# Reordering the opening of a fused decoder layer: packed constants, modulation products placed between the first norms, and a different order of q units

**Trace summary.** How to read it: one execution, slowest core, us unless ns; L and a number is a source line. 1 busy time by engine, 2 the same in 40 slices (tenths; PEclk the granted TensorE clock), 3 DMA queues, 4 the chain that set the end, 5 groups by cost and what they waited for, 6 DMA issues and landing times.

```text
span 1441.8 us, 28294 instructions; the slowest of 8 cores (1427.0 to 1441.8 us)
## 1 busy us (share of the span) xinstructions
PE 1267.0 (88%) x8997; PEld 722.2 (50%) x8997; DVE 782.7 (54%) x1721; ACT 655.8 (45%) x1489; POOL 89.3 (6%) x169
## 2 busy tenths in 40 slices
PE   0497889999899999988899899999879889969997
PEld 0264545555465545555566455554555555535442
DVE  1236875225566535788622656644548832556644
ACT  2514665114755554466511654453336631455522
POOL 0000000000110000000000001000100000011000
PEclk9998999999999999999999999999989999989999
DMA  9746365764498577731465455555993238548563
GB/s 186 132 99 113 64 117 109 117 115 91 86 168 150 93 157 156 181 67 23 89 114 95 86 107 97 89 101 106 184 211 68 51 64 145 90 91 131 102 109 108
DMA packets 39471, 160.85 MB, mean 112 GB/s; under 512 B 8928, under 2 KB 12128, under 8 KB 31200
## 3 DMA queue, kind: packets, MB, share of 16 engines
q0 software_dynamic: 29648, 127.97, 52.8%
q1 hardware_dynamic: 9680, 31.07, 6.6%
HBM read 277.03 MB, written 13.89 MB: 202 GB/s over the span
## 4 chain that ended last, share of the span: by engine, by line
PE 40%; DVE 26%; issue 12%; DMA 10%; ACT 9%; DVEq 2%; ACTq 0%; SPq 0%; POOL 0%; POOLq 0%
PE ps L458 29%; PE ps L819 7%; DVE B_sb L1495 5%; DVE C_sb L1490 5%; DVE mneg L1344 4%; DVE xl L1341 4%; ACT ge L1081 4%; DMA arena<-ckT 2%; DMA x<-xin 2%; DMA ring<-wmg_t 2%; ACT hT L883 2%; DMA xl<-xin 1%; ACT sg L855 1%; DVE arena L1502 1%; DMA ring<-wadaT_t 1%
## 5 line engine op out<-in xcount | busy, mean ns | idle before, releaser
L458 PE MATMUL ps<-hT,ring 128*128 128x512 bf16 (+2 forms) x4544 | 761.2, 325 | 47.9 <-ACT hT L883 15.1
L458 PEld LDWEIGHTS ps<-hT,ring 128*128 128x128 bf16 x4544 | 414.2, 99 | 370.2 <-issue 113.8
L819 PE MATMUL ps<-ring,arena 128*128 128x512 bf16 x748 | 166.1, 382 | 3.7 <-DMA ring<-wdn_t 2.7
L1447 DVE TENSOR_TENSOR C_sb<-ps,sg 128x512 bf16<-128x512 f32 (+2 forms) x96 | 51.5, 536 | 170.7 <-PE ps L458 168.6
L1081 ACT ACTIVATE ge<-B_sb 128x512 bf16<-128x512 bf16 (+2 forms) x132 | 66.7, 505 | 169.0 <-DVE B_sb L1495 169.0
L1046 ACT ACTIVATE sg<-ps 128x512 bf16<-128x512 f32 (+2 forms) x96 | 45.1, 473 | 194.0 <-PE ps L458 140.6
L458 PE MATMUL ps<-arena,ring 128*128 128x512 bf16 (+2 forms) x768 | 125.8, 317 | 0.0
L1502 DVE TENSOR_TENSOR arena<-ps,ge 128x512 bf16<-128x512 f32 (+2 forms) x132 | 70.8, 536 | 100.3 <-ACT ge L1081 99.4
L819 PEld LDWEIGHTS ps<-ring,arena 128*128 128x128 bf16 x748 | 72.8, 98 | 91.0 <-issue 7.9
L974 ACT ACTIVATE sg<-xl,mneg 128x256 bf16<-128x256 f32 (+1 forms) x256 | 106.9, 490 | 13.8 <-DVE mneg L1350 13.6
L992 ACT ACTIVATE xn<-ps 128x1024 bf16<-128x1024 bf16 x60 | 61.4, 1024 | 72.9 <-PE ps L648 72.8
(11 more groups left out here) (140 smaller groups left out, 1117.1 us busy)
## 6 DMA issues: line engine op xcount, KB each, us to landing
ring<-wup_t POOLq DMA_DIRECT2D x66, 512.0 KB, 7.3
ring<-wmg_t POOLq DMA_DIRECT2D x24, 1024.0 KB, 9.9
ring<-wcv_t POOLq DMA_DIRECT2D x24, 768.0 KB, 8.4
ring<-wdn_t POOLq DMA_DIRECT2D x12, 1024.0 KB, 8.6
x<-xin SPq DMA_DIRECT2D x17, 512.0 KB, 25.6
y<-x SPq DMA_DIRECT2D x17, 512.0 KB, 5.7
ring<-wadaT_t POOLq DMA_DIRECT2D x8, 1024.0 KB, 13.4
ring<-wq_t POOLq DMA_DIRECT2D x6, 1024.0 KB, 10.8
```

The source lines that it names most:

```text
L458: ins = e.matmul(ps[:, b, 0:n], lhsT=lhs(kc), rhs=rhs(kc), start=(kc == 0), stop=(kc == 7))
L819: ins = e.matmul(ps[:, tt, 0:512], lhsT=AR[:, jf, tt * 128:(tt + 1) * 128], rhs=wv[:, jf - a, :], start=(jf == 0), stop=(jf == NJF - 1))
```

**Old kernel.**

| | before |
|---|---|
| median of 3 runs, us | 1444.03 |
| lowest and highest, us | 1443.04, 1577.87 |
| the profiled execution, its own time, us | 1443.29 |
| its span on the slowest core (core 4), us | 1441.8 |
| spans of the 8 cores, us | 1427.0 to 1441.8 |
| PE busy, share of the span | 1267.0 us, 88% |
| VectorE / ScalarE busy | 54% / 45% |
| matmuls of 128x512 in the projections (line 458), mean | 325 ns |
| chain that ended last: PE / VectorE / issue / DMA / ScalarE | 40 / 26 / 12 / 10 / 9% |

**Computes.**

```python
mod = jax.nn.silu(c) @ w_ada + b_ada
sh1, sc1, g1, sh2, sc2, g2 = [m[:, None, :] for m in jnp.split(mod, 6, axis=-1)]
h = _rmsnorm(x, norm1_g) * (1.0 + sc1) + sh1
proj = h @ w_in
b_gate, c_gate, xa, q, k, v, ga, gb = jnp.split(proj, cuts, axis=-1)
```

**Patch.** The eight constant tensors beside the states and the identity become two: `set` (what the opening needs: c, vecA, sinks, row, qsc) is loaded first, `late` (base, vecB, bs, blk) after the states. Tiles 4 and 5 of x are loaded only after the third modulation product, and the states and `late` only after q unit 3 of the first group. TensorE runs the first modulation product after two transposes instead of after three. ScalarE takes the squares and the scaling of tiles 4 and 5 after q units 0 and 2 instead of ahead of the q stage. In the first chunk all eight q units of the first group come ahead of those of the second group, and the late tiles' transposes stand after units 4 and 6. VectorE copies the sample states after the v stage.

```diff
-    for block in ([("q", j) for j in range(4)], [("q", j) for j in range(4, 8)], [("k", h) for h in range(4)]):
+    qs = [("q", j) for j in range(8)]
+    for block in (([qs] if ci == 0 else [qs[0:4], qs[4:8]]) + [[("k", h) for h in range(4)]]):
         for gi in ((1, 0) if ci == LAST else (0, 1)):
             units += [b + (gi,) for b in block]
...
-        elif i in (1, 2):
+        elif i in (0, 2):
+            out.append(("lsq", group_tiles(0, 1)[i // 2], 0))
+        elif i in (4, 6):
             out.append(between.pop(0))
...
-            for tt in range(3):
-                norm_T(1, 0, tt)
-            for u in range(4):
+            norm_T(1, 0, 0)
+            norm_T(1, 0, 1)
+            ada_T(0, 0)
+            norm_T(1, 0, 2)
+            for u in range(1, 4):
                 ada_T(u, u % 2)
             norm_T(1, 0, 3)
...
+                    if kind_ == "lsq":
+                        norm_sq(1, 0, j)
+                        norm_xn(1, 0, j)
+                        continue
...
-            for tt in range(6):
+            for tt in range(4):
                 norm_sq(1, 0, tt)
                 norm_xn(1, 0, tt)
-                if tt == 3:
-                    for t2 in range(4):
-                        norm_out(1, 0, t2)
+            for tt in range(4):
+                norm_out(1, 0, tt)
...
-            e.wait_ge(S["d_stc"], 16)
-            e.tensor_copy(out=ues[:, :, :, 0:2], in_=stc_sb.rearrange("p (j s r) -> p j s r", j=8, r=2)).then_inc(
-                S["dve_set"], tick("dve_set", "ues"))
-            e.wait_ge(S["d_stf"], 16)
-            e.tensor_copy(out=aes[:, :, :, 0:2], in_=stf_sb.rearrange("p (j s r) -> p j s r", j=NJF, r=2)).then_inc(
-                S["dve_set"], tick("dve_set", "aes"))
             for ci in range(NCH):
                 qk_stage(ci)
                 v_stage(ci)
+                if ci == 0:
+                    sample_states()
                 conv_stage(ci)
...
-            e.dma_start(out=c_f[:], in_=cT_d).then_inc(S["d_c"], 16)
-            e.dma_start(out=vecA[:], in_=vecA_d).then_inc(S["d_vecA"], 16)
-            e.dma_start(out=sinks[:], in_=sink16_d).then_inc(S["d_sink"], 16)
-            e.dma_start(out=row[:], in_=row_d).then_inc(S["d_row"], 16)
-            e.dma_start(out=qsc[:], in_=qsc_d).then_inc(S["d_qsc"], 16)
-            for tt in range(6):
+            e.dma_start(out=set_sb[:], in_=set_d).then_inc(S["d_set"], 16)
+            for tt in range(4):
                 load_x(0, tt)
+            e.wait_ge(S["pe_ada"], at("pe_ada", "T", 2))
+            for tt in range(4, 6):
+                load_x(0, tt)
+            e.wait_ge(S["pe_qk"], at("pe_qk", 0, "q", 3, 0))
             e.dma_start(out=stc_sb, in_=stc_d).then_inc(S["d_stc"], 16)
             e.dma_start(out=stf_sb, in_=stf_d).then_inc(S["d_stf"], 16)
-            e.dma_start(out=base[:], in_=base_d).then_inc(S["d_base"], 16)
-            e.dma_start(out=vecB[:], in_=vecB_d).then_inc(S["d_vecB"], 16)
-            e.dma_start(out=blk[:], in_=blk_d).then_inc(S["d_bs"], 16)
-            e.dma_start(out=bs[:], in_=bs_d).then_inc(S["d_bs"], 16)
+            e.dma_start(out=late_sb[:], in_=late_d).then_inc(S["d_late"], 16)
             e.wait_ge(S["pe_qk"], at("pe_qk", 0, "k", 3, 1))
```

More of the change, by code:

```diff
@@ L255 @@
 SEMS = (["d_w%d" % i for i in range(NW)] + ["d_x%d" % i for i in range(6)] + ["d_y%d" % i for i in range(6)] +
-        ["d_xl0", "d_xl1", "d_id", "d_c", "d_vecA", "d_vecB", "d_sink", "d_stc", "d_stf", "d_base", "d_bs", "d_row", "d_qsc", "d_fg", "d_gb1", "d_gb2",
+        ["d_xl0", "d_xl1", "d_id", "d_set", "d_stc", "d_stf", "d_late", "d_fg", "d_gb1", "d_gb2",
          "d_okc", "d_ovc", "d_vc", "d_kc", "d_ok", "d_ov", "d_oc", "d_of",
@@ L276, in build @@
     xin = din("xin", [TT_ALL, D])
-    cT_d = din("cT", [128, 256])
+    set_d = din("set", [128, 369])
+    late_d = din("late", [128, 474])
     stc_d = din("stc", [128, 256])
@@ L282, in build @@
     ckT_d = din("ckT", [128, 16, 2, 128])
[L283 to L290, removed]
     ident_d = din("ident", [128, 128])
@@ L333, in build @@
         ring = sb("ring", [128, RING], BF16)
[L334 to L338, removed]
         nsink16 = sb("nsink16", [128, 16], F32)
@@ L346, in build @@
         ses = sb("ses", [128, 16], F32)
-        blk = sb("blk_sb", [128, 16], F32)
         o_sb = [sb("o_sb%d" % i, [128, 1024], BF16) for i in range(2)]
@@ L372, in build @@
         ident_b = sb("ident_b", [128, 128], BF16)
-        vecA = sb("vecA_sb", [128, 72], F32)
-        vecB = sb("vecB_sb", [128, 66], F32)
-        c_f = sb("c_f", [128, 256], F32)
+        set_sb = sb("set_sb", [128, 369], F32)
+        late_sb = sb("late_sb", [128, 474], F32)
         scT = sb("scT", [128, 8, 32], BF16)
@@ L378, in build @@
         scS = sb("scS", [128, 8, 128], BF16)
+        c_f, vecA, sinks = set_sb[:, 0:256], set_sb[:, 256:328], set_sb[:, 328:360]
+        row, qsc = set_sb[:, 360:361], set_sb[:, 361:369]
+        base, vecB, bs, blk = late_sb[:, 0:256], late_sb[:, 256:322], late_sb[:, 322:458], late_sb[:, 458:474]
         t1s = [C_sb[i].bitcast(BF16)[:, 0:512] for i in range(2)]
@@ L908, in qk_stage @@
                         if ci == 0 and kind_ == "q" and j == 0 and gi == 0:
-                            e.wait_ge(S["d_qsc"], 16)
+                            e.wait_ge(S["d_set"], 16)
                         if kind_ == "q" and kind == "s":
@@ L1063, in up_evac @@
                 if ci == 0 and jf == 0 and gi == 0:
-                    e.wait_ge(S["d_vecB"], 16)
+                    e.wait_ge(S["d_late"], 16)
                 if (jf, gi) in FFN_SAME_BUF:
@@ L1115, in down_stage @@
                         norm_sq(3, ci, tt)
-            e.wait_ge(S["d_c"], 16)
+            e.wait_ge(S["d_set"], 16)
             e.activation(out=scT[:].rearrange("p k c -> p (k c)"), in_=c_f[:], func=AF.Silu).then_inc(S["act_set"], tick("act_set", "scT"))
-            for tt in range(6):
+            for tt in range(4):
                 norm_sq(1, 0, tt)
                 norm_xn(1, 0, tt)
-                if tt == 3:
-                    for t2 in range(4):
-                        norm_out(1, 0, t2)
+            for tt in range(4):
+                norm_out(1, 0, tt)
             for ci in range(NCH):
@@ L1177, in ada_T @@
                 if u == 0:
-                    e.wait_ge(S["d_vecA"], 16)
+                    e.wait_ge(S["d_set"], 16)
                 e.tensor_tensor(out=modT[:, 4 * u:4 * u + 4, :], in0=ps[:, b, 0:128].rearrange("p (c s) -> p c s", s=32)[:, :, 0:17],
@@ L1253, in qk_stage, with sample_states @@
                     final_y(ci - 1, fins.pop())
+            def sample_states():
+                e.wait_ge(S["d_stc"], 16)
+                e.tensor_copy(out=ues[:, :, :, 0:2], in_=stc_sb.rearrange("p (j s r) -> p j s r", j=8, r=2)).then_inc(
+                    S["dve_set"], tick("dve_set", "ues"))
+                e.wait_ge(S["d_stf"], 16)
+                e.tensor_copy(out=aes[:, :, :, 0:2], in_=stf_sb.rearrange("p (j s r) -> p j s r", j=NJF, r=2)).then_inc(
+                    S["dve_set"], tick("dve_set", "aes"))
             def v_stage(ci):
@@ L1277, in sample_logits @@
                 if bi == 0:
-                    e.wait_ge(S["d_bs"], 32)
-                    e.wait_ge(S["d_row"], 16)
+                    e.wait_ge(S["d_late"], 16)
+                    e.wait_ge(S["d_set"], 16)
                 ns = min(16, 3 * bi + 3) - 3 * bi
@@ L1329, in softmax @@
                 if ci == 0 and qb == 0 and hk == 0:
-                    e.wait_ge(S["d_base"], 16)
+                    e.wait_ge(S["d_late"], 16)
                 if hk >= 2 or qb > 0:
@@ L1547, in dve_program @@
             e.memset(vsb[:, :, :, 64:65], 1.0).then_inc(S["dve_set"], tick("dve_set", "ones"))
-            e.wait_ge(S["d_sink"], 16)
+            e.wait_ge(S["d_set"], 16)
             e.tensor_scalar(out=nsink16[:], in0=sink16, scalar1=-1.0, scalar2=None, op0=ALU.mult).then_inc(
                 S["dve_set"], tick("dve_set", "nsink"))
-            e.wait_ge(S["d_row"], 16)
+            e.wait_ge(S["d_set"], 16)
             e.tensor_scalar(out=nsinkr[:], in0=row[:, 0:1], scalar1=-1.0, scalar2=None, op0=ALU.mult).then_inc(
@@ L1724, in _prep_shared @@
     W = w_in.reshape(8, 128, 6656)
-    sh = {}
+    sh, small = {}, {}
     w_ada = np.asarray(inp["w_ada"][0], f).reshape(8, 128, 6, 1024)
@@ L1749, in _prep_shared @@
     colsA += [np.asarray(inp["conv_w"][0], f).reshape(24, 128)]
-    sh["vecA"] = np.ascontiguousarray(np.concatenate(colsA, axis=0).T)
-    sh["vecB"] = np.ascontiguousarray(np.asarray(inp["ffn_conv_w"][0], f).reshape(66, 128).T)
+    small["vecA"] = np.ascontiguousarray(np.concatenate(colsA, axis=0).T)
+    small["vecB"] = np.ascontiguousarray(np.asarray(inp["ffn_conv_w"][0], f).reshape(66, 128).T)
     sh["gb"] = np.ascontiguousarray(np.broadcast_to(
@@ L1755, in _prep_shared @@
     sh["ident"] = np.eye(128, dtype=f)
```

(19 more changed lines are left out.)

**Predicted.** TensorE was taken to bound the span from the first q unit on, with waits for data ahead of it. q 17 us earlier, less 1 us of waits, nets 16: 1444 to 1428 us, 8 in 10 between 1419 and 1438.

**After the run.** Change in run time: -0.91%.

| | before | after |
|---|---|---|
| median of 5 runs, us | 1444.03 | 1429.23 |
| lowest run, us | 1442.24 | 1427.72 |
| profiled execution, its own time, us | 1443.29 | 1427.72 |
| its span on the slowest core, us | 1441.8 (core 4) | 1426.2 (core 6) |
| spans of the 8 cores, us | 1427.0 to 1441.8 | 1411.6 to 1426.2 |

The ratio is 0.9909, 95% interval 0.9882 to 0.9936: 0.9% less time. This ratio and the later ones leave disturbed executions out, and the medians do not: the executions that count here have means of 1443.1 and 1430.0 us, 13.1 us apart, where the medians differ by 14.8. The constants that became two transfers were nine tensors, not eight: c, vecA, sinks, row and qsc in `set`, base, vecB, bs and blk in `late`.

What follows compares the result with a forecast made beforehand.

Steps and rivals of the forecast that it cites:

- Small transfers pay for their place, not for their bytes, and x comes early without them: Opening loads: half-kilobyte row needs 12.9 us for queueing; without four small transfers, x tiles 0 and 1 arrive during modulation loads.
- The fourth modulation load goes out near 21 us: Opening: fourth load issued when the first modulation product is done, near 21 us instead of 42.5; loads' median landing 19.2 us.
- It lands 15 us later, at 36: Fourth modulation load, behind the second and third: given 15 us from issue where it took 10.7, landing at 36 instead of 53.2.
- The tail from landing to the first q product stays 8.3 us: From the fourth modulation load's landing to first q product: same 8.3 us, so q starts near 44.5 instead of 61.5.
- If the second x tile comes as late as 26 us, the load goes out near 30 and the gain is about 12: Lower bound, opening: second x tile at 26 us, fourth modulation load out near 30, gain about 12 less 1 us.
- The q order and the late squares cost 1 us: q stage: new q order and late tiles' squares cost about 1 us of waits inside a full TensorE stretch.
- The gain is carried to the end: Whole kernel: the opening's 17 us, less 1 us of waits, counted as a net 16 us of kernel time.
- the rival by which x still lands near 29 us: Opening: x behind weights, fourth load only some 3 us earlier; late states and constants cost attention 5 us: 1446; no separate chance.

**Why the prediction was right, and which term was mis-sized.**

The main cause: in the kernel before, four small constant loads (vecA, sinks, row, qsc) stood between the first load and the x tiles on SyncE's queue, beside three modulation loads of 1 MB each on GpSimd's. Where both queues have work they pass one packet each in turn (104 against 104 from 10 to 15 us), whatever the packet holds, so row (0.5 KB) landed at 15.3 us, qsc (4 KB) at 22.3 and x 0 (512 KB) only at 29.9 us. (vecA and sinks, issued before the weights, landed at 5.0 and 6.3 us; they cost above all the place of x ahead of the weights.) With the packed load x 0 is issued ahead of the weights with nothing small in front, and came at 7 us. Packing those constants alone, on the kernel before, moved the first q product from 60.7 to 50.6 us (median of the cores) and the time from 1441.2 to 1431.1 us, ratio 0.9935. Splitting the packed load again in the changed kernel gave 1438.8 us (0.9982 of the kernel before), and adding four loads of 0.5 KB behind it 1439.0 (0.9993).

Point by point:

- **Small transfers pay for their place, not for their bytes, and x comes early without them.** Right: x 0 is squared from 6.9 us where it was 29.2. The prediction gave this wholly to the place in the queue. (The eleven transfers that it counted in flight beside the first x tile and the modulation loads leave out the five other x tiles.) A part is the moment of issue: with SyncE held until the packed load had landed, so that x went out at 3.6 us behind the weights but with nothing small in front, x 0 was squared from 18.3 us and q started 4.2 us later than with x issued at 1.5.
- **The fourth modulation load goes out near 21 us.** Right: 20.0 on the slowest core, 20.5 in the median, though two of its parts offset each other. It took the median landing of three loads, 19.2 us after issue, for the first; that one landed 16.0 us after its issue, at 18.2, and its product with the next issue, for which nothing was allowed, took the other 1.8 us.
- **It lands 15 us later, at 36.** This is the step that missed, a term too small: it took 19.4 us and landed at 39.4. The prediction had the second and third load ahead of it, but gave their rest too little time: the x tiles, now early, had 43.2% of the DMA engines from 3 to 20 us, and at 20 us only 1.60 of the 3.2 MB ahead of the fourth load had moved. An estimate: the other 1.6 MB and the fourth load's 1.05 MB take 17 us at the 158 GB/s that GpSimd's queue had from 20 to 39.4 us (3.06 MB in 19.4 us). The remaining 2 to 3 us would go to the next load, wq 0, issued at 28.4 us, of which some 0.4 MB moved in that stretch; no run shows that apart. With x 4, x 5, the states and the late constants loaded right behind x 3 again, 1.7 MB more, the fourth product started 2.7 us later still. The picture behind the term was wrong in part too: it let the landing follow the issue. With three transposes put back ahead of the first product the load was issued at 26.4 instead of 20.5 us, and q started at 47.5 instead of 47.3. From 20 to 40 us the DMA engines are busy all the time (share 1.00), and the landing is set by what they still have to carry. So placing the first product earlier on TensorE, through which the prediction reached its 21 us, brought nothing that the q start shows.
- **The tail from landing to the first q product stays 8.3 us.** Nearly: 39.4 to 48.0 is 8.6. q started at 47.3 us on core 4 where 44.5 was forecast and 61.5 had been; the gain there was 14.2 us, not 17.
- **If the second x tile comes as late as 26 us, the load goes out near 30 and the gain is about 12.** The kernel that holds x back until the packed load has landed met the condition: x 1 was squared from 26.1 us and the load went out at 31.6. Its first q product came at 51.5, 9.2 us earlier than before.
- **The q order and the late squares cost 1 us.** A term too large: they cost nothing to be seen: the median gain of the cores was 13.2 us at the first q product and 13.3 us at the end of q and k, and TensorE was busy for 29.99 of the first 30.5 us.
- **The gain is carried to the end.** Right: between 12.8 and 14.3 us at each of the points read up to the end of the span. The sample states and late constants, now loaded later, landed 3.5 to 5.2 us after their issue at 57 to 59 us, and are first read at 88.7 and 89.3 us; no engine is seen waiting for them.

In the sum, 17 less 1 was forecast, 13 to 14 less 0 was measured at the core level, and 13.1 us by the ratio of 0.9909; the medians went from 1444.03 to 1429.23 us where 1428 stood. The two small misses, 3 us and 1 us, went opposite ways. That the forecast came as near as it did is partly owed to this. Of the rival by which x still lands near 29 us, the fourth load goes out only some 3 us earlier and the kernel gains nothing, the first half is just what the changed kernel did with the packed load split again or with the four tiny loads (x 0 from 28.5 and 28.7 us, the load 3.6 and 3.4 us earlier), with times 0.2% and 0.1% below the kernel before.

**What to carry to other kernels.**

Where a wide stream of weights runs on one queue, count the transfers ahead of the first needed tile on the other queue, not their bytes: pack small constants into one tensor, and issue what the critical path needs before the stream begins. All transfers compared here have 128 rows; what one with fewer rows costs was not measured. Look at the busy share of the DMA engines before crediting an earlier issue with an earlier landing: with a share of 1.00 from 20 to 40 us, issuing the fourth load 5.9 us earlier did not start q measurably earlier, and moving 1.7 MB of other loads out of the way did, by 2.7 us. Here, of 13.4 us of earlier q, 10.1 came with the packing, 2.7 with the deferrals, and 0.6 with all the rest, the reordered product included. In the time of the kernel only the packing is shown by itself (0.9935); the intervals cannot tell the rest apart.

**What the hardware showed that was not expected.**

- Tensors of 0.5 KB, 4 KB and 512 KB held the queue beside the weights for about the same time: in the kernel before, qsc (4 KB) landed 7 us behind row (0.5 KB) and x 0 (512 KB) 7.6 us behind qsc, and x 1 (512 KB) was at hand 7.8 us behind x 0 when x was issued behind the weights.
- The first transfer issued behind the start of the weights took about twice as long as the following one: 12.9 us for row, 14.6 for x 0. For x 0, issued at 3.6 us, the trace shows that no packet of its queue moved until 9 us, while the weights' queue moved 123 from 4 to 8 us. Nothing run here tells why.
- An x tile issued 0.7 us before the first weights was at hand at 6.9 us, one issued 1.4 us behind their first issue at 18.3: a shift of 2 us in the issue cost 11 us in the landing.
